# The expert slot table of a mixture-of-experts block: 64 scattered DMAs replaced by one-hot matrix products

### What is the reference?

```python
h2 = (rms_norm(x, norm2_g[l]) * (1 + scale2) + shift2).reshape(B * S, D)      # 1024 tokens, D = 1024
ffn = (swiglu(h2, w_s_gate[l], w_s_up[l], w_s_down[l])                        # shared expert, width 256
       + routed_experts(h2, w_router[l], router_bias[l], w_e_gate[l], w_e_up[l], w_e_down[l]))
x = x + gate2 * ffn.reshape(B, S, D)

def routed_experts(...):        # 64 experts of width 256, each token goes to 8 of them
    scores = sigmoid(h @ w_router)
    ...                         # 4 of 8 groups, then the top 8 experts; gates = scores / sum * 2.5
    order = argsort(flat_e)     # assignments sorted by expert, each expert padded to whole blocks
    slot_tok = full((n_slots,), T).at[dest].set(flat_tok[order])
    slot_w = zeros((n_slots,)).at[dest].set(flat_w[order])
    ...                         # per block: rows = h_pad[tok]; y = swiglu(rows, expert e)
    acc.at[tok].add(y * w)      # and the rows are added back to their tokens
```

### Which lines change?

The table in DRAM goes, with its padding at the start, the 64 indirect DMAs and the read back. In their place, for each of 16 units of 4x128 assignments, VectorE compares an index row with the slot's row and with the slot's tile (two one-hots of 128x512), GpSimd multiplies one of them by the token number, ScalarE by the two parts of the gate, and TensorE adds four products of 128x128 by 128x384 into one bank, which at the end holds the table (`tb`). The units have three sets of buffers. Fourteen units lie between shared gate and up products, two after the first shared down tile. Two shared gate and up products move ahead of the last two router products. The store of each token tile of the output is issued by ScalarE behind its shared down product and has its own semaphore, as have the three shared weights. The clearing of the gather buffers and the splitting of the first expert's weights move in among the shared down tiles, and the two buffers of split expert weights swap places; the second expert's weight load waits for the last table unit. The core of the diff:

```diff
-        gu_parts = [over(f"gate_up_parts{b}", A, 8192) for b, A in enumerate((A_HG, A_O))]
+        gu_parts = [over(f"gate_up_parts{b}", A, 8192) for b, A in enumerate((A_O, A_HG))]
...
+        row_one_hot = [over(f"row_one_hot{r}", A_QK + 6144 + 512 * r, 512) for r in range(3)]
+        one_hot_values = [over(f"one_hot_values{r}", A, 1536) for r, A in enumerate((A_VI, A_VI + 1536, A_W + 1536))]
...
-        for t in range(TT + 3):
+        shared = [(kind, f, half) for f in range(2) for half in range(2) for kind in ("sg", "su")]
+        for t in range(TT + 1):
             if t < TT:
                 for half in range(2):
                     job("out", t, half)
             if t >= 3:
                 job("rt", t - 3)
-            if 2 <= t < TT + 2:
+            if t >= 2:
                 for kh in range(2):
                     job("tr2", t - 2, kh)
-        shared = [(kind, f, half) for f in range(2) for half in range(2) for kind in ("sg", "su")]
+        job(*shared.pop(0))
+        for kh in range(2):
+            job("tr2", TT - 1, kh)
+        job("rt", TT - 2)
+        job(*shared.pop(0))
+        job("rt", TT - 1)
+        units = iter(range(2 * TT))
         for n, j in enumerate(shared):
             job(*j)
             if n == 0:
                 job("pos")
                 job("cnt")
                 job("eid")
+            else:
+                for _ in range(2 if n == 1 else 3):
+                    job("tb", next(units))
         for t in range(TT):
             for half in range(2):
                 job("sd", t, half)
+            if t == 0:
+                for u in units:
+                    job("tb", u)
...
-                    for src, o in ((w_s_gate, 0), (w_s_up, FE)):
-                        sp.dma_start(ws_gu[:, :, o:o + FE], src[0].rearrange("(p k) n -> p k n", k=KD)
-                                     ).then_inc(ws_in, 16)
-                    sp.dma_start(ws_d, w_s_down[0].rearrange("(k p) n -> p k n", p=P)).then_inc(ws_in, 16)
+                    for i, src in enumerate((w_s_gate, w_s_up)):
+                        sp.dma_start(ws_gu[:, :, FE * i:FE * i + FE], src[0].rearrange("(p k) n -> p k n", k=KD)
+                                     ).then_inc(ws_in[i], 16)
+                    sp.dma_start(ws_d, w_s_down[0].rearrange("(k p) n -> p k n", p=P)).then_inc(ws_in[2], 16)
...
             for b in range(2):
+                if b:
+                    wait_filled(sp, "tb", 2 * TT - 1)
                 load_gate_up(b, b)
                 load_down(b, b)
-            for t in range(TT):
-                sp.wait_ge(acc_half, 2 * t + 2)
-                sp.dma_start(out[P * t:P * t + P, :], x2[:, t, :]).then_inc(acc_out, 16)
...
+                elif kind == "tb":
+                    u = j[1]
+                    pe.wait_ge(hot_ready, u + 1)
+                    pe.wait_ge(hot_gate, u + 1)
+                    pe.wait_ge(hot_token, u + 1)
+                    for q in range(4):
+                        last = mm(ps[7][:, 0:3 * P], hot_row[u % 3][:, q, :],
+                                  hot_val[u % 3][:, q, :, :].rearrange("p v i -> p (v i)"),
+                                  u == 0 and q == 0, u == 2 * TT - 1 and q == 3, True)
...
+                    act.wait_ge(gates_ready, 2 * (u // 2) + 2)
+                    for q in range(4):
+                        s = 4 * u + q
+                        A(hot_val[u % 3][:, q, 1, :], hot_tile[u % 3][:, q, :], ACT.Identity,
+                          scale=gate_hi[:, s:s + 1].bitcast(F32))
+                        ins = A(hot_val[u % 3][:, q, 2, :], hot_tile[u % 3][:, q, :], ACT.Identity,
+                                scale=gate_lo[:, s:s + 1])
+                    ins.then_inc(hot_gate, 1)
+                elif kind == "sd" and j[2]:
+                    t = j[1]
+                    act.wait_ge(acc_half, 2 * t + 2)
+                    act.dma_start(out[P * t:P * t + P, :], x2[:, t, :]).then_inc(acc_out[t], 16)
+                    if t == 2:
+                        wait_filled(act, "su", 1, 1)
+                        weights_hi(0, 0, False)
+                    if t == 4:
+                        act.wait_ge(tab_ready, 3)
+                        for b in range(2):
+                            gather_index(b, b, False)
...
-            act.wait_ge(acc_out, 16 * (TT + 1))
-            weights_hi(0, 0, False)
+            act.wait_ge(acc_out[2], 16)
+            move_xT(0, 0)
+            gather_index(2, 0)
             weights_hi(1, 1, False)
             down_hi(0, 0, False)
-            act.wait_ge(tab_in, 16)
-            for b in range(2):
-                gather_index(b, b, False)
-            move_xT(0, 0)
-            gather_index(2, 0)
+            act.wait_ge(acc_out[4], 16)
             silu(0, 0, False)
+            act.wait_ge(acc_out[3], 16)
             move_xT(1, 1)
             gather_index(3, 1)
+            act.wait_ge(acc_out[5], 16)
...
+            def gates_of_slots(t):
                 wide = [P, TOPK, NE]
-                for t in range(TT):
-                    mine = s8[:, TOPK * t:TOPK * t + TOPK]
-                    if t >= 2:
-                        dve.wait_ge(pay_ready, t - 1)
-                    step(V(eqb[:, t % 2], bc(r_sl[:, t:t + 1, :], wide), bc(mine.unsqueeze(2), wide), ALU.is_equal))
-                    step(V(eqb[:, t % 2], eqb[:, t % 2], bc(r_gate[:, t:t + 1, :], wide), ALU.mult))
-                    dve.tensor_reduce(pay[:, TOPK * t:TOPK * t + TOPK, 1], eqb[:, t % 2], AX, ALU.add
-                                      ).then_inc(pay_ready, 1)
+                at = slice(TOPK * t, TOPK * t + TOPK)
+                step(V(eqb[:, 0], bc(r_sl[:, t:t + 1, :], wide), bc(s8[:, at].unsqueeze(2), wide), ALU.is_equal))
+                step(V(eqb[:, 0], eqb[:, 0], bc(r_gate[:, t:t + 1, :], wide), ALU.mult))
+                step(dve.tensor_reduce(gate8[:, at], eqb[:, 0], AX, ALU.add))
+                dve.tensor_copy(gate_hi[:, at], gate8[:, at]).then_inc(gates_ready, 1)
+                dve.wait_ge(gates_ready, 2 * t + 1)
+                V(gate_lo[:, at], gate8[:, at], gate_hi[:, at].bitcast(F32), ALU.subtract).then_inc(gates_ready, 1)
+            def one_hots(u):
+                wide = [P, 4, P]
+                at = slice(4 * u, 4 * u + 4)
+                if u == 0:
+                    dve.wait_ge(iota_ready, 1)
+                if u >= 3:
+                    wait_filled(dve, "tb", u - 3)
+                iota = bc(iota_f.unsqueeze(1), wide)
+                V(hot_row[u % 3], iota, bc(row_f[:, at].unsqueeze(2), wide), ALU.is_equal)
+                V(hot_tile[u % 3], iota, bc(tile_f[:, at].unsqueeze(2), wide), ALU.is_equal).then_inc(hot_ready, 1)
+            def slot_table():
+                wait_filled(dve, "tb", 2 * TT - 1)
+                dve.tensor_scalar(tab[:, :, 0], ps[7][:, 0:P], float(T), None, ALU.add).then_inc(tab_ready, 1)
+                dve.tensor_copy(tab[:, :, 1], ps[7][:, P:2 * P]).then_inc(tab_ready, 1)
+                dve.wait_ge(tab_ready, 2)
+                V(tab[:, :, 1], tab[:, :, 1], ps[7][:, 2 * P:3 * P], ALU.add).then_inc(tab_ready, 1)
...
+                    if half and t in (3, 4):
+                        dve.wait_ge(acc_out[t - 3], 16)
+                        dve.memset(xg[t - 3], 0.0).then_inc(xg_zero, 1)
+                    if half and t in (5, 6):
+                        weights_lo_half(0, 0, t - 5)
...
-            dve.wait_ge(acc_out, 16 * (TT + 1))
-            for b in range(2):
-                dve.memset(xg[b], 0.0).then_inc(xg_zero, 1)
-            weights_lo(0, 0)
+            rows_lo(0, 0)
             weights_lo(1, 1)
-            dve.wait_ge(tab_in, 16)
-            rows_lo(0, 0)
+            dve.wait_ge(acc_out[4], 16)
             product(0, 0, False)
...
-            pool.wait_ge(pad_out, 16)
-            for s in range(TT * TOPK):
-                if s % TOPK == 0:
-                    pool.wait_ge(pay_ready, s // TOPK + 1)
-                pool.indirect_dma_start(out=tab_d, out_offset=bass.IndirectOffsetOnAxis(ap=rowi[:, s:s + 1], axis=0),
-                                        in_=pay[:, s, :], in_offset=None).then_inc(scat_out, 16)
-            pool.wait_ge(scat_out, 16 * TT * TOPK)
-            pool.dma_start(tab, tab_d.rearrange("(p i) c -> p i c", p=P)).then_inc(tab_in, 16)
-            pool.wait_ge(acc_out, 16 * (TT + 1))
-            pool.wait_ge(xg_zero, 2)
+            pool.iota(iota_f, pattern=[[1, P]], base=0, channel_multiplier=0,
+                      allow_small_or_imprecise_dtypes=True).then_inc(iota_ready, 1)
+            for u in range(2 * TT):
+                pool.wait_ge(hot_ready, u + 1)
+                pool.tensor_scalar(hot_val[u % 3][:, :, 0, :], hot_tile[u % 3], tokid[:, u // 2:u // 2 + 1], None,
+                                   ALU.mult).then_inc(hot_token, 1)
...
+                    pool.wait_ge(xg_zero, i + 1)
```

(125 more changed lines are left out.)

### What did one profiled run look like?

The page is one execution under the profiler, slowest core; times in us unless marked ns, Lnnn a source line. Parts: engine busy times, 40 slices in busy tenths (PEclk is TensorE's granted clock), DMA queues, the critical chain, the costliest instruction groups (busy, mean ns, idle before and its releaser), DMA issues.

```text
span 2460.0 us, 34908 instructions
## 1 busy us (share of the span) xinstructions
PE 2268.0 (92%) x10428; PEld 1733.6 (70%) x10428; DVE 1764.7 (72%) x1956; ACT 1339.8 (54%) x1718; POOL 994.4 (40%) x614
## 2 busy tenths in 40 slices
PE   2899999788899998999499999999999999999997
PEld 2687777544466665774278788888888888888886
DVE  7314666688532334474589999999999999999997
ACT  4213534588510112220167777777777777787875
POOL 1000000277410000115646655665666655555554
PEclk9899999899999999989799999999999999999999
DMA  7021011000223334122367777798887544543343
GB/s 276 18 69 35 26 44 52 14 1 1 93 79 106 103 94 159 52 95 104 116 253 230 245 219 218 237 319 299 268 250 237 177 124 131 190 123 89 97 148 111
DMA packets 138797, 338.18 MB, mean 137 GB/s; under 512 B 30257, under 2 KB 77361, under 8 KB 115953
## 3 DMA queue, kind: packets, MB, share of 16 engines
q1 hardware_dynamic: 99872, 269.82, 30.6%
q0 software_dynamic: 38864, 67.55, 12.4%
HBM read 542.04 MB, written 77.79 MB: 252 GB/s over the span
## 4 chain that ended last, share of the span: by engine, by line
PE 72%; DVE 8%; issue 6%; ACT 6%; POOL 4%; DMA 4%; SPq 0%; DVEq 0%; POOLq 0%; ACTq 0%
PE ps L645 67%; PE ps L856 4%; ACT tmp L931 3%; POOL slot_table L1883 3%; DMA gate_up<-in_w_e_up 2%; DMA region<-in_w_ada 1%; ACT region L931 1%; PE ps L874 1%; DVE tmp L1282 1%; DVE gate_up_parts L1744 1%; DVE rows_low L1738 1%; DVE gate_parts L1532 1%; DMA region<-in_w_out 0%; DVE down_low L1725 0%; POOL keep_low L1843 0%
## 5 line engine op out<-in xcount | busy, mean ns | idle before, releaser
L645 PE MATMUL ps<-gate_up_parts,rows_high 128*128 128x512 f32 x2032 | 643.6, 398 | 15.0 <-DVE rows_low L1738 15.0
L1744 DVE TENSOR_TENSOR gate_up_parts<-gate_up,gate_up_parts 128x2048 fp32r<-128x2048 f32 x256 | 576.9, 2294 | 3.8 <-ACT gate_up_parts L1158 3.8
L1158 ACT CAST gate_up_parts<-gate_up 128x2048 fp32r<-128x2048 f32 x256 | 476.2, 1911 | 47.2 <-DMA out_rows<-region 39.0
L645 PEld LDWEIGHTS ps<-gate_up_parts,rows_high 128*128 128x128 f32 x2032 | 375.7, 190 | 91.3 <-issue 13.7
L645 PE MATMUL ps<-gate_up_parts,rows_low 128*128 128x512 f32 x1016 | 400.5, 394 | 0.0
L645 PE MATMUL ps<-region 128*128 128x512 f32 (+10 forms) x1392 | 354.6, 467 | 33.0 <-ACT region L931 14.6
L1907 POOL DMA_INDIRECT out_rows<-region,tmp x127 | 277.6, 2185 | 201.2 <-issue 84.5
L1918 POOL TENSOR_TENSOR down_low<-region,down_high 128x1024 fp32r<-128x1024 f32 x127 | 308.2, 2427 | 7.1 <-issue 3.1
L645 PEld LDWEIGHTS ps<-region 128*128 128x128 f32 (+3 forms) x1392 | 149.2, 169 | 206.1 <-issue 153.6
L1896 POOL DMA_INDIRECT region<-h_rows,tmp x128 | 137.3, 1072 | 304.9 <-PE ps L856 258.0
L1173 ACT CAST down_high<-region 128x1024 fp32r<-128x1024 f32 x254 | 253.3, 1047 | 1.0 <-DMA region<-in_w_e_down 1.0
(11 more groups left out here) (279 smaller groups left out, 3874.7 us busy)
## 6 DMA issues: line engine op xcount, KB each, us to landing
gate_up<-in_w_e_gate SPq DMA_DIRECT2D x128, 1024.0 KB
gate_up<-in_w_e_up SPq DMA_DIRECT2D x128, 1024.0 KB
region<-in_w_e_down SPq DMA_DIRECT2D x127, 1024.0 KB
region<-in_w_in SPq DMA_DIRECT2D x36, 512.0 KB, 4.2
region<-in_w_ada SPq DMA_DIRECT2D x64, 256.0 KB, 2.7
region<-in_w_ada SPq DMA_DIRECT2D x4, 2048.0 KB, 16.1
region<-in_x SPq DMA_DIRECT2D x16, 512.0 KB, 13.6
out_rows<-region SPq DMA_DIRECT2D x9, 512.0 KB, 2.6
```

The costliest lines, as they stand in the source:

```text
L645: return pe.matmul(o, l, r, start=start, stop=stop, skip_group_check=skip)
L1158: act.copy(gu_hi[b][:, :, ks, :], e_gu[b][:, :, ks, :]).then_inc(w_hi, 1)
L1744: dve.tensor_tensor(gu_lo[b][:, :, ks, :], e_gu[b][:, :, ks, :], gu_hi[b][:, :, ks, :].bitcast(F32), ALU.subtract).then_inc(w_lo, 1)
```

### How fast was the old version?

| what | value |
|---|---|
| time, median of 3 runs | 2465.34 us (2464.52 to 2472.68) |
| the profiled execution: own time / span | 2461.97 us / 2460.0 us |
| busy share: TensorE, VectorE, ScalarE, GpSimd | 92%, 72%, 54%, 40% |
| mean granted TensorE clock | 0.972 |
| chain of waits, shares by engine | PE 72%, DVE 8%, issue 6%, ACT 6%, POOL 4%, DMA 4% |
| the 64 table DMAs on GpSimd | first starts at 1122.2 us, last at 1214.5 us; 0.97 us each (median) |
| first gather of routed rows | starts at 1220.36 us |

### What happened to the run time?

Slower: a run takes 1.6% more time than it did.

| | before | after |
|---|---|---|
| time, median | 2464.93 us (2464.03 to 2472.68, 4 runs) | 2504.11 us (2502.18 to 2513.65, 4 runs) |
| ratio to before, 95% interval | | 1.016 [1.0126, 1.0193] |
| profiled execution: own time / span | 2461.97 / 2460.0 us | 2502.18 / 2500.4 us |
| first matmul of the first expert | 1229.3 us | 1271.0 us |
| from there to the end of the span | 1230.7 us | 1229.4 us |

The account below looks back on a forecast made before the run. The prediction took GpSimd's DMA chain to bound the stretch before the first expert product, with TensorE setting the pace afterwards. Starting that product 11 us earlier plus about 3 us of clock gave 2465 - 14 = 2451 us, range 2441 to 2461.

Parts of the forecast that it names:

- GpSimd's chain of 64 DMAs: Before the first expert product: GpSimd's indirect DMAs start at 1122 us, first gather only at 1220.4; some 36 us TensorE idling.
- Sixteen units cost VectorE about 43 us: Table building on VectorE: two compares a unit, about 1.4 us, plus 2.6 us every second unit, besides evacuations.
- ScalarE is in step with VectorE: Table building on ScalarE: eight 128x128 activations a unit, each under 0.38 us, under 3 us a unit, matching VectorE.
- TensorE ends the shared down tiles at 1213: After units 14 and 15: seven down tiles, 24 us, hide gather and split; first expert product about 1218, 11 us earlier.
- The clock stays up: TensorE in the first two expert tiles: no lowered clock after idling, saving about 3 us more.
- The strongest way to the other side: Table units: serial buffer hand-over behind 6.9 us products, late second expert load; first product 15 us later, 2480 us; slower 0.04.
- The slot numbers come later: Ahead of the table units: slots delayed by two shared products, 13.7 us for a pair; first unit at 1133 us.

### Why was the prediction wrong?

The forecast was 2451 us, 14 us faster; measured was 2504 us, 39 us slower.

**The main cause.** The changed kernel loses 41.7 us of TensorE time in waits at the 16 table units, because the engine that evacuates the product ahead of a group of units (VectorE an up or down product, ScalarE a gate product) does its part of that group only after this evacuation. This engine stands at the evacuation while TensorE does the product (7.0 us at full clock), and TensorE stands while it then builds. The recurring waits also lowered the granted clock, which cost some 16 us more. With both builders taking each group ahead of that evacuation, and nothing else changed, the waits were 7.5 us, and the kernel took 2461 us beside 2468 for the kernel before, ratio 0.997 [0.9955, 0.9984]: some 43 us less than the changed kernel, by the order in two engines' streams alone. With VectorE alone doing so they were 21.1 us and the kernel took 2482 us; with ScalarE alone 31.4 us and 2492 us.

- *GpSimd's chain of 64 DMAs bounds this stretch, and about 36 us of TensorE idling are at stake.* Right: they left the chain of waits. The idling came back in another place.
- *Sixteen units cost VectorE about 43 us, from 1133 to about 1187 us.* This is the step that failed. The durations were right: the compares, two a unit, take 0.68 us and start 0.6 us apart, and ScalarE's eight activations start 0.29 us apart, 2.3 us a unit. What failed is the overlap: the sum let the builders work while TensorE did its products, and the engine that evacuates the product did not. In the changed kernel the last unit is on TensorE only at 1235.7. With both builders ahead, the first unit's compares start at 1133.2 and the last unit is on TensorE at 1185.5, which is the forecast's own timetable. The diff and the profile of the kernel before could have told it: each engine runs one stream, the diff emits the units behind each product's evacuation in the same job list for all engines, and VectorE's row before its evacuation of an up product showed 13 us of waiting for TensorE. In that wait it builds nothing that is written behind it: in the changed kernel it stood 20.9 us before such an evacuation, though for the last 13 of them the buffers of the next unit were free. The Trainium skill, "PSUM — Partial Sum Buffer", section "Engine vs sequencer instructions", says that the queues of ScalarE, VectorE and GpSimd are strict FIFO; the trace agrees.
- *ScalarE is in step with VectorE.* Its pace was, its place was not: it stood 9.5 us at the evacuation of a gate product, for the last 8 of them with one-hots lying ready.
- *TensorE ends the shared down tiles at 1213 and the first expert product starts at 1218.* The first expert product started at 1271.0 in the changed kernel, and at 1220.6 with both builders ahead. Of the 50.4 us between these two, 34.2 are the difference of the waits (41.7 less 7.5), and 16.2 are matmul time: for the same 217 matmuls TensorE is busy for 97.0 us in the one and 80.8 in the other. The granted clock over them is 0.78 and 0.93; in the changed kernel a unit's four matmuls take mostly 1.62 us instead of 0.94, and the products between the groups 7.9 to 8.1 us instead of 7.0. In that stretch the clock moves between its two levels, 1.2 and 2.4 GHz, as groups of units, with 5 to 8 us of waits in each, and products take turns. The Trainium skill, "TensorE: Matmul & The Clock Gate", section "HAM oscillation — how this bites in real kernels", describes a kernel that falls to the low clock in the wait of each round of its loop and pays again in each round; the trace agrees.
- *The clock stays up, which saves 3 us in the first two tiles.* In the changed kernel 2 us of this came: the 24 gate and up matmuls of the first tile keep TensorE busy for 7.1 us and those of the second for 5.6, and before they did for 7.6 and 7.2. With both builders ahead it did not come: 8.4 and 7.2 us, at a granted clock of 0.64 and 0.76. In both kernels TensorE waits 4.1 us for VectorE's last evacuation just ahead of the expert rows' transposes, and then 2.4 us for their split; VectorE's clearing of the gather buffers and its first weight split stand among those evacuations. No run moved them. With the right hand-over order the kernel is about 7 us faster than before, and not 14.
- *The strongest way to the other side: the engines hand the buffers around in series, with each group waiting behind a product, 2480 us.* The first half of this is what happened, with a chance of 4 in 100 put on slower and the size too small: it counted on 15 us more at the first expert product, and there were 42, as every group pays and the clock falls. Its other half, that the late load of the second expert starves the first tiles, is not the cause: from the first expert product to the end the kernel takes 1229.4 us, and took 1230.7 before.
- *The slot numbers come later, behind two shared products, 13.7 us.* Right, by 11 us against the kernel before, and this is not what costs: with these two products put back behind the router products the slot numbers came 8.4 us earlier, and the kernel was some 12 us slower still. TensorE then waited 7.1 us for the selection of the experts, and the first table unit started 4.5 us later.

Open: with both builders ahead, the tile loop of the profiled execution takes 1235.7 us from the first expert product to the end, some 5 us more than before. It took 1229.4 us in the changed kernel, 1234.9 with VectorE alone ahead, 1239.2 with ScalarE alone ahead and 1234.7 with the two shared products put back, though its code is the same in all of them. Each number is one execution, and the cause of the spread is not shown.

### What carries over to other kernels?

When small units of work are threaded between large products, write each engine's stream by itself: an engine that both evacuates products and builds operands has to build the next group before it waits for the product in front of it, or it leaves buffers empty that it could fill. To price such a change, do not divide the sum of durations by engine; walk one round of the loop through each engine's stream and ask what it stands at while the product runs. Count also the clock: here each 2 us of recurring waits cost nearly 1 us more in slower matmuls. With both builders ahead 34.2 us less waiting came with 16.2 us less matmul time, with VectorE alone 20.6 with 8.4, with ScalarE alone 10.3 with 4.5.

### What did the runs show of the hardware?

VectorE and GpSimd can slow each other. In the changed kernel VectorE's multiply of 128x512 (line 1506) takes 0.69 us alone, and took 1.06 us beside a product of GpSimd. GpSimd's product took 1.94 us there, and 1.56 at 1150.54, when VectorE stood at an evacuation. It does not hold for all that overlaps: a compare of 128x512 (line 1522) beside the GpSimd product that starts at 1140.00 took its usual 0.68 us. No run took GpSimd's product away. Rows of VectorE's timeline, then of GpSimd's, 1140 to 1235 us:

```profile
1140.42 0.68 DVE L1522 TENSOR_TENSOR region<-region 128x512 f32<-128x512 f32 x1
...
1211.34 1.06 DVE L1506 TENSOR_TENSOR region<-region,sqx 128x512 f32<-128x512 f32 x1
...
1227.81 0.69 DVE L1506 TENSOR_TENSOR region<-region,sqx 128x512 f32<-128x512 f32 x1
```

```profile
1140.00 4.27 POOL L1963 TENSOR_SCALAR one_hot_values<-region,tokid 128x512 fp32r<-128x512 f32 x2 [50.61 <-DVE region L1522]
...
1150.54 1.56 POOL L1963 TENSOR_SCALAR one_hot_values<-region,tokid 128x512 fp32r<-128x512 f32 x1 [0.99 <-DVE region L1522]
...
1210.80 1.94 POOL L1963 TENSOR_SCALAR one_hot_values<-region,tokid 128x512 fp32r<-128x512 f32 x1 [21.36 <-DVE region L1522]
```

The Trainium skill, "GPSIMD Engine Reference", section "1. Specifications", says that GpSimd shares its SBUF interfaces with VectorE, with contention for VectorE instructions that read two inputs from SBUF; the trace agrees for the multiply and does not show it for the compare.
